# Two-layer streaming trunk on one core: GLU, HGRN2 output and the last expert quad's left halves moved ahead

## The chip, the cores and the metric

The kernel runs on one core of one Trainium2 chip. Its time is the device time of that core in microseconds. Three runs of the kernel before gave 740.82, 741.11 and 744.07 us, median 741.11 us. A core has TensorE (PE; its weight loads are shown as PEld), VectorE (DVE), ScalarE (ACT), GpSimd (POOL) and SyncE (SP), and 16 DMA engines that they share. Here SP issues nearly all transfers, in one queue and strictly in the order in which they are written.

## The reference

```python
h = x                                            # (1, 256, 1024) float32
for layer in range(2):
    hn = rmsnorm(h, norm_mix[layer])
    h = h + (mixer_ab if layer == 0 else mixer_cd)(hn, ...)
    h = h + hier_moe(rmsnorm(h, norm_ffn[layer]), ...)      # 32 experts, top-2 of one group
return rmsnorm(h, norm_final)

def mixer_cd(xn, ...):
    u, q, fg, ig, og = split(xn @ w_in)          # five parts of 512 columns
    y = s5(u);  z = gelu(y)
    y_s5 = z * sigmoid(z @ w_glu + b_glu)        # the GLU
    o = hgrn2(q, log_f(fg), k(fg), v=ig)
    o = head_rmsnorm(o, out_norm) * silu(og)
    return concat([y_s5, o]) @ w_out             # 1024 x 1024
```

An expert computes silu(x @ w_gate) * (x @ w_up) @ w_down with 256 hidden columns; each of its three matrices is 1 MB, and every expert's matrices are read.

## The kernel before

The 256 tokens are two blocks (b = 0, 1) of 128 rows of `H`. Weights pass through a ring of 12 slots of 1 MB, and some large tables that are free at the time serve as further homes (`spare`). The planner `take()` hands out slots in turn, and the load of a slot waits for the release `done[s]` of its previous use.

Layer 1's mixer reads its input projection in ten half units of 256 columns (`plan1`: u, f, q, i, g, two each). PE's order is written by hand: the first half of a unit, pieces of the S5 recurrence (`s5_in`, `s5_out`) and of the HGRN2 levels (`level`), then the second half. The last half unit, n = 9, is the second of the output gate g. After it come the HGRN2 output (L1930 to 1933, 24 matrix instructions), the GLU (L1921, 32 instructions), the transposes of the normalised heads (`head_transposes`, L1555), and then the output projection `out_parts` (L1544): four pairs of weight slots, each of 24 products of three kinds, since weight and input are split in a high and a low part (`split_hi` on ACT, `split_lo` on DVE; `mix_hi` and `mix_part` for the input, S5 rows in the first half of `MT1`, HGRN2 rows in the second). Pairs 0 and 1 need only the S5 rows. In the last pair the two blocks end one after the other, so that `add_out` (L904) adds block 0 while PE works on block 1.

The experts run in eight quads of four. A quad's products are gate and up (L1605, 64 instructions each), gather of the next quad (L1589), transposes (L1614, L1618), down (L1637, left and right 512 columns, 16 instructions each), copies of both halves to `Y` (L631, L633 on ACT), and combine (L1650: four products, left half for both blocks, then right half for both). For the last quad the down weights are loaded in halves, all left ones first. After the last quad `add_experts` (L1222) adds both halves of a block to `H`, and `norm` takes the squares of the whole row (L606), the root (L607), the reciprocal (L828) and the scaled row (L835, at the end of the kernel L839).

What orders the work around the change: each engine's queue is in order of writing; SP's queue after layer 1's mixer loads starts with the experts' matrices. I number them m: m = 4 to 7 are quad 0's up, 8 to 11 its down, 12 to 15 quad 1's gate, 16 to 19 its up, 20 to 23 its down. By `take()`, m = 7 reuses the slot of the last half unit, m = 11 that of the GLU weights, m = 12, 13, 15 and 19 those of the four output pairs, and m = 20 to 23 those of quad 0's gate. m = 9 waits for the HGRN2 output (`o_psum`), m = 10 for the head transposes (`hT_psum`), m = 14, 16 and 17 for the end of the output projection, m = 18 for the router's products.

Of the kernel before, what the change touches and what calls it, by code (L numbers as in the profile page):

```python
# [15 lines left out]
P = 128  # L16
# [49 lines left out]
def hybrid_trunk(nc, x, norm_mix, norm_ffn, norm_final, ab_w_in, ab_gate_bias, ab_head_norm,  # L66
# [5 lines left out]
    with ctx:  # L72
# [75 lines left out]
        def shaped(a, *shape):  # L148
            names = "abcd"[:len(shape)]
            if len(shape) == 1:  # L150
# [89 lines left out]
                 {6: ETf, 8: GTf, 9: high[2], 10: high[1], 14: SINf, 16: COSf, 17: high[0], 18: XTf}]  # L240
# [3 lines left out]
        squares = [squares[0], squares[1], squares[0], [arena[:, 0:D], arena[:, 3 * NH * T:4 * NH * T]], squares[1]]  # L244
# [85 lines left out]
        left_in = sem("left_in")  # L330
        act_step, dve_step, pool_step = sem("act_step"), sem("dve_step"), sem("pool_step")
# [74 lines left out]
        def _(sp):  # L406
# [12 lines left out]
            def free_spare(layer, m):  # L419
# [4 lines left out]
                elif home is SINf or home is COSf or home is high[0]:  # L424
# [169 lines left out]
        def _(act):  # L594
            a = Steps(act, act_step)
            sc = nc.scalar
            def norm(k):

                a.add(sc.activation(rms[:, 15:16], cst[:, 1:2], ACT.Sqrt))
                for b in range(NB):  # L600
                    j = 2 * k + b
                    if k == 0:
                        act.wait_ge(x_in[b], 16)
                    else:
                        act.wait_ge(h_ready, 2 * (k - 1) + b + 1)
# [16 lines left out]
            def moe(layer):  # L622
# [4 lines left out]
                def quad(i, sems, at, wait_gate, wait_down):  # L627
# [3 lines left out]
                    sc.activation(Y[:, 0:512], bank[0][:, :], ACT.Copy).then_inc(sems.of("y"), 1)  # L631
                    wait_down()
                    sc.activation(Y[:, 512:1024], bank[1][:, :], ACT.Copy).then_inc(sems.of("y"), 1)  # L633

                for i in range(NQ):
                    (_, _, g_n, g_done), (_, _, d_n, d_done) = [experts_of[layer][i][k][QE - 1] for k in (0, 2)]
                    quad(i, main, NQ * layer + i, lambda: act.wait_ge(g_done, g_n), lambda: act.wait_ge(d_done, d_n))
# [11 lines left out]
                with act.If(n_extra > 0):  # L649
                    with act.Fori(0, XQ) as i:  # L650
                        quad(i, extra[layer], i, lambda: act.wait_ge(*extra[layer].count("gate_psum", i)),
                             lambda: act.wait_ge(*extra[layer].count("down_psum", i)))

# [98 lines left out]
            for n, (kind, half, s, use) in enumerate(plan1):  # L752
# [10 lines left out]
                if n == 9:  # L763
                    for j in range(NH):
                        act.wait_ge(y_psum, j + 1)
                        sc.activation(uT[:, j, :].rearrange("p (k t) -> p t k", t=2), y_of(j), ACT.Gelu_apprx_tanh)\
                            .then_inc(gelu_ready, 1)
                act.wait_ge(done[s], use)
# [16 lines left out]
            for q in range(OUT1, OUT1 + 3):  # L785
                split_hi(q)
            for b in range(NB):
                act.wait_ge(o_psum, b + 1)
                sc.activation(HN1[:, b], bank[2 + b][:, :].rearrange("p (h e) -> p h e", e=DH), ACT.Copy)\
                    .then_inc(o_ready, 1)  # L790
            head_rms(1)
            for j in range(NH):
                if j < 2:
                    act.wait_ge(glu_psum, 1)
                else:
                    act.wait_ge(done[glu_at[0]], glu_at[1])
                sc.activation(glu_gate[:, j, :], bank[j // 2][:, (j % 2) * T:(j % 2 + 1) * T], ACT.Sigmoid,
                              bias=PT[:, 64 + j:65 + j]).then_inc(glu_sig, 1)
            act.wait_ge(ys5_ready, NH)
            mix_hi(MT1, MT1_hi, 0, NH)  # L800
# [6 lines left out]
            for q in range(OUT1 + 3, len(split)):  # L807
# [12 lines left out]
        def _(dve):  # L820
# [51 lines left out]
            def head_scale(k, hn, so):  # L872
# [4 lines left out]
                d.then(v.tensor_tensor(h8, h8, s5[:, 23, 0:8].unsqueeze(2).to_broadcast([P, NB * NH, DH]), ALU.mult))  # L877
                for b in range(NB):
# [16 lines left out]
            def add_out(first, s, use):  # L895

                for b in range(NB):
                    if b == 0:
                        dve.wait_ge(out_psum, first // 4 + 1)
                    else:  # L900
                        dve.wait_ge(done[s], use)
                    for n in range(2):
                        hv = H[:, b, n * 512:(n + 1) * 512]
# [250 lines left out]
            def moe(layer):  # L1154
# [47 lines left out]
                for i in range(NQ):  # L1202
# [777 lines left out]
```

## Time and profile before

| | |
|---|---|
| median of three runs | 741.11 us |
| the profiled execution | 744.37 us, its span 742.6 us |
| PE busy | 625.6 us (84%) |
| DVE busy | 297.1 us (40%) |
| ACT busy | 162.0 us (22%) |
| POOL busy | 96.3 us (13%) |
| read from HBM | 238.96 MB, 323 GB/s over the span |
| mean granted TensorE clock | 0.939 of full speed |

Times in the rows are microseconds from the start of the span, unless marked ns. The chain of waits is the work that ended last, followed back from the last instruction; a timeline lists instructions of one engine, merged when they are alike, with the idle time before them and what ended it in brackets. A window line gives the busy time of each engine in a stretch, the granted clock (1.00 is full speed, 0.50 half) and what the DMA engines did. fp32 products are shown as two instructions each.

### The profile page before, as it was taken

Reading aid. Unit: us, or ns where it says so; the run is one execution under the profiler, and the core shown is the slowest. Engines: PE = TensorE matmul, PEld = TensorE weight load, DVE = VectorE, ACT = ScalarE, POOL = GpSimd, SP = SyncE. Lnnn points to the kernel's source line nnn. Section 1 sums busy time; section 2 is a strip of 40 time slices with the busy share of each in tenths; the row PEclk is TensorE's granted clock in tenths of the full one; section 3 lists DMA queues with packets and bytes.
Section 4 is the critical chain, followed back from the end, with each engine's and each line's share of the span. In section 5 each row is a group of like instructions: output and inputs, shape, how many; then the busy total and the mean of one; then the engine's idle time right before and its main releaser. Section 6 shows DMA issues by size and latency. Waiting matters only on the chain.

```text
span 742.6 us, 13410 instructions
## 1 busy us (share of the span) xinstructions
PE 625.6 (84%) x5905; PEld 453.8 (61%) x5905; DVE 297.1 (40%) x698; ACT 162.0 (22%) x225; POOL 96.3 (13%) x65
## 2 busy tenths in 40 slices
PE   8999979999969587589699999889999676875974
PEld 6999977865525344346488787768755343442541
DVE  3802396671334254510319778646711110110102
ACT  4545344302200000030211134633100000000002
POOL 4786600000000000600000335000000000000000
PEclk9999999999998898899999999979999988979898
DMA  9989748769999999999992233755899999999992
GB/s 276 317 252 285 295 134 319 291 255 423 421 419 421 421 420 422 419 421 394 346 366 79 111 114 116 283 177 214 326 410 372 424 421 420 421 421 421 421 402 109
DMA packets 71383, 240.95 MB, mean 324 GB/s; under 512 B 15612, under 2 KB 40216, under 8 KB 47768
## 3 DMA queue, kind: packets, MB, share of 16 engines
q1 hardware_dynamic: 70168, 237.92, 82.7%
q10 hardware_dynamic: 1152, 2.11, 0.8%
q8 instruction: 50, 0.82, 0.4%
q14 instruction: 13, 0.11, 0.0%
HBM read 238.96 MB, written 1.05 MB: 323 GB/s over the span
## 4 chain that ended last, share of the span: by engine, by line
PE 47%; DMA 28%; DVE 14%; SPq 5%; ACT 2%; issue 2%; POOL 0%; POOLq 0%; DVEq 0%; ACTq 0%
DMA ring<-in_moe_w_up_dram 25%; PE pair L1605 10%; PE pair L1754 8%; PE pair L1516 5%; PE pair L1544 5%; PE pair L1637 3%; DMA ring<-in_moe_w_down_dram 3%; PE pair L1589 3%; SPq L460 2%; SPq L465 2%; PE bank L1544 2%; PE pair L1650 2%; PE pair L1519 1%; SPq L462 1%; PE pair L1838 1%
## 5 line engine op out<-in xcount | busy, mean ns | idle before, releaser
L1605 PE MATMUL pair<-ring,arena 128*32 128x256 f32 x1904 | 136.4, 432 | 67.6 <-DMA ring<-in_moe_w_up_dram 47.6
L1605 PEld LDWEIGHTS pair<-ring,arena 128*32 128x32 f32 x1904 | 77.4, 124 | 124.7 <-issue 96.6
L1189 DVE TENSOR_TENSOR arena<-arena,pair 128x256 f32<-128x256 f32 x16 | 6.7, 421 | 239.0 <-PE pair L1605 238.9
L1637 PE MATMUL pair<-ring,arena 128*32 128x512 f32 x464 | 58.6, 595 | 12.1 <-DMA ring<-in_moe_w_down_dram 4.3
L1589 PEld LDWEIGHTS pair<-arena,XN 128*128 128x128 f32 x512 | 58.4, 192 | 6.9 <-issue 5.8
L1589 PE MATMUL pair<-arena,XN 128*128 128x128 f32 x512 | 61.4, 278 | 1.0 <-DVE arena L1163 1.0
L1754 PE MATMUL pair<-hi_parts 128*128 128x256 f32 x208 | 60.1, 289 | 2.1 <-DVE arena L1320 2.1
L560 POOL TENSOR_TENSOR ring_lo<-ring,hi_parts 128x1024 fp32r<-128x1024 f32 x23 | 57.1, 2493 | 28.1 <-ACT hi_parts L686 27.8
L631 ACT ACTIVATE arena<-pair 128x512 f32<-128x512 f32 x16 | 9.6, 597 | 232.4 <-PE pair L1637 232.4
L686 ACT ACTIVATE hi_parts<-ring 128x1024 fp32r<-128x1024 f32 x42 | 43.8, 1054 | 41.0 <-PE pair L1754 19.4
L1754 PEld LDWEIGHTS pair<-hi_parts 128*128 128x128 f32 x208 | 40.6, 195 | 2.7 <-DVE arena L1320 2.3
L1754 PE MATMUL pair<-hi_parts,ring_lo 128*128 128x256 f32 x144 | 41.5, 288 | 0.0
L1754 PE MATMUL pair<-XT_lo,hi_parts 128*128 128x256 f32 x144 | 41.4, 288 | 0.0
L1637 PEld LDWEIGHTS pair<-ring,arena 128*32 128x32 f32 x464 | 16.9, 109 | 38.5 <-issue 27.0
L1516 PE MATMUL pair<-XT,ring 128*128 128x256 f32 x160 | 37.8, 394 | 0.0
L1181 DVE TENSOR_TENSOR arena<-pair,NW 128x512 f32<-128x512 f32 x32 | 21.9, 690 | 33.6 <-PE pair L1589 33.6
L1650 PE MATMUL pair<-arena 128*128 128x512 f32 x64 | 34.4, 618 | 0.0
L629 ACT ACTIVATE arena<-pair 128x256 f32<-128x256 f32 x16 | 6.1, 383 | 128.7 <-PE pair L1605 128.7
L1516 PEld LDWEIGHTS pair<-XT,ring 128*128 128x128 f32 x160 | 30.9, 197 | 5.2 <-issue 0.6
L1650 PE MATMUL bank<-arena 128*128 128x512 f32 x64 | 32.7, 592 | 0.0
L563 POOL TENSOR_TENSOR COS<-iota,s 128x2048 f32<-128x2048 f32 x1 | 3.6, 3608 | 213.3 <-DVE chmask L1150 213.3
L1544 PE MATMUL pair<-hi_parts,mix_parts 128*128 128x512 f32 x80 | 28.1, 417 | 2.9 <-DVE ring_lo L885 2.9
(439 smaller groups left out, 1021.3 us busy)
## 6 DMA issues: line engine op xcount, KB each, us to landing
ring<-in_moe_w_gate_dram SPq DMA_DIRECT2D x62, 1024.0 KB, 18.0
ring<-in_moe_w_up_dram SPq DMA_DIRECT2D x57, 1024.0 KB, 18.1
ring<-in_moe_w_down_dram SPq DMA_DIRECT2D x50, 1024.0 KB, 19.0
ring<-in_ab_w_in_dram SPq DMA_DIRECT2D x14, 1024.0 KB, 11.7
ring<-in_cd_w_in_dram SPq DMA_DIRECT2D x10, 1024.0 KB, 12.1
ring<-in_moe_w_down_dram SPq DMA_DIRECT2D x16, 512.0 KB, 14.8
ring<-in_ab_w_out_dram SPq DMA_DIRECT2D x4, 1024.0 KB, 9.5
arena<-in_moe_w_down_dram SPq DMA_DIRECT2D x4, 1024.0 KB, 6.9
```

Of the source, the lines that this page charges most:

```text
L460: sp.dma_start(columns(to, 0), columns(src(k, i * QE + r), 0)).then_inc(left_in, 16)
L465: sp.dma_start(columns(to, 1), columns(src(2, (NQ - 1) * QE + r), 1)).then_inc(landed, 16)
L560: pool.tensor_tensor(w_lo, w, w_hi.bitcast(F32), ALU.subtract).then_inc(lo_ready, 1)
L686: sc.activation(w_hi, w, ACT.Copy).then_inc(hi_ready, 1)
L1181: v.tensor_tensor(XG[:, 4 * g:4 * g + 4, :], bank[g][:, :].rearrange("p (c t) -> p c t", t=P), NW[:, 2 * layer + 1, 4 * g:4 * g + 4].unsqu ...
L1516: ins = mm(ps[g], w[:, c, g * P:(g + 1) * P], XT[:, c, :], start=c == 0, stop=c == KC - 1)
L1544: ins = mm(bank[first + 2 * bb + n][:, :], m, w[:, cut_n], start=start and k == 0 and j == 0, stop=stop and k == 1 and j == 2)
L1589: ins = mm(bank[c // 4][:, (c % 4) * P:(c % 4 + 1) * P], xc[:, b, c, :], S[:, b], start=b == 0, stop=b == NB - 1)
L1605: ins = mm((up_ps if k else gate_ps)[cols_of[r], :], XG[:, c, cols_of[r]], w[:, c, :], start=c == 0, stop=c == KC - 1)
L1637: ins = mm(bank[n][cols_of[r], :], HT[:, c, cols_of[r]], w[:, c, n * 512:(n + 1) * 512], start=c == 0, stop=c == 1)
L1650: ins = mm(bank[4 + 2 * b + n][:, :], Q[:, b], Y[:, n * 512:(n + 1) * 512], start=start, stop=stop)
L1754: ins = mm(ps[g], wt, xs, start=cx == 0 and m == 0, stop=cx == KC - 1 and m == 2)
```

## The change

Five things are changed.

1. In layer 1's mixer PE does the GLU and the HGRN2 output between the two halves of the last half unit. The GLU's sums go to banks 6 and 7. ACT's splits of the first three output weights, the sigmoids, the copies of the HGRN2 output, the high part of the S5 rows and the heads' root come ahead of the copy of the last half unit; DVE's order is changed to suit.
2. The output projection begins with its S5 pair as soon as the S5 rows are split; the head transposes stand between the first and the second pair. The Silu of the output gate and the multiplication by it stand ahead of these transposes.
3. In the last pair of both output projections block 1's left half is finished ahead of its right half, and added on its own.
4. In the last quad of both layers the left halves are combined, added to `H` and squared before the right down weights are waited for; an Identity activation forms scale times sum plus epsilon, which the later root takes as its bias. After the right weights only the right halves are combined, added and squared.
5. Three of layer 1's spare homes are dealt out anew: m = 14 goes to `high[0]`, which waits for the head transposes only; m = 16 and 17 go to SIN and COS, which still wait for the end of the projection.

The branch for overflowing experts is adapted too; it is not taken with these inputs' counts in the profiled execution (no line of it has an instruction).

```diff
         spare = [{8: GTf, 9: high[1], 10: high[2], 14: SINf, 16: COSf, 17: high[0], 18: XTf},
-                 {6: ETf, 8: GTf, 9: high[2], 10: high[1], 14: SINf, 16: COSf, 17: high[0], 18: XTf}]
+                 {6: ETf, 8: GTf, 9: high[2], 10: high[1], 14: high[0], 16: SINf, 17: COSf, 18: XTf}]
...
@@ ScalarE, norm(k): only the right half is squared here @@
+                    if k in (2, 4):
+                        a.then(sc.activation(squares[k][b][:, 512:], H[:, b, 512:], ACT.Square,
+                                             accum_out=stat[:, j:j + 1]))
+                        sc.activation(rms[:, j:j + 1], stat[:, j:j + 1], ACT.Sqrt, bias=rms[:, 8 + k + b:9 + k + b],
+                                      scale=1.0 / D).then_inc(rms_ready, 1)
+                        continue
...
+            def left_squares(layer):
+                k = 2 * layer + 2
+                for b in range(NB):
+                    j = 8 + k + b
+                    act.wait_ge(left_added, NB * layer + b + 1)
+                    a.then(sc.activation(squares[k][b][:, 0:512], H[:, b, 0:512], ACT.Square,
+                                         accum_out=stat[:, j:j + 1]))
+                    a.then(sc.activation(rms[:, j:j + 1], stat[:, j:j + 1], ACT.Identity, bias=cst[:, 0:1],
+                                         scale=1.0 / D))
...
                     sc.activation(Y[:, 0:512], bank[0][:, :], ACT.Copy).then_inc(sems.of("y"), 1)
+                    if last:
+                        left_squares(layer)
                     wait_down()
...
@@ ScalarE, layer 1's mixer, n == 9, ahead of the copy of the last half unit @@
+                    for q in range(OUT1, OUT1 + 3):
+                        split_hi(q)
+                    for j in range(NH):
...
+                        sc.activation(glu_gate[:, j, :], bank[6 + j // 2][...], ACT.Sigmoid, ...)
+                    for b in range(NB):
+                        act.wait_ge(o_psum, b + 1)
+                        sc.activation(HN1[:, b], bank[2 + b][...], ACT.Copy).then_inc(o_ready, 1)
+                        if b == 0:
+                            act.wait_ge(ys5_ready, NH)
+                            mix_hi(MT1, MT1_hi, 0, NH)
+                    head_rms(1)
...
             sc.activation(SO1, SO1, ACT.Silu).then_inc(so_ready, 1)
-            for q in range(OUT1, OUT1 + 3):
-                split_hi(q)
...
+            split_hi(OUT1 + 3)
...
@@ VectorE, add_out: the last two 128x512 additions wait one by one @@
                     for n in range(2):
+                        if b == 0:
+                            dve.wait_ge(out_psum, first // 2 + 1)
+                        elif n == 0:
+                            dve.wait_ge(out_psum, first // 2 + 2)
+                        else:
+                            dve.wait_ge(done[s], use)
...
@@ VectorE, end of moe(layer): left halves first, right halves with h_ready @@
+                for b in range(NB):
+                    dve.wait_ge(left_acc, NB * layer + b + 1)
+                    add_experts(b, 0).then_inc(left_added, 1)
                 n_extra = dve.value_load(xid[0:1, XB:XB + 1], min_val=0, max_val=XB)
...
                 for b in range(NB):
                     dve.wait_ge(main.of("acc_psum"), NB * layer + b + 1)
-                    add_experts(b).then_inc(h_ready, 1)
+                    add_experts(b, 1).then_inc(h_ready, 1)
...
@@ VectorE, layer 1's mixer, after a_full @@
+            for q in range(OUT1, OUT1 + 3):
+                split_lo(q)
+            for j in range(NH):
+                dve.wait_ge(glu_sig, j + 1)
+                v.tensor_tensor(MT1[:, j, :], uT[:, j, :], glu_gate[:, j, :], ALU.mult).then_inc(ys5_ready, 1)
+            def o_wait(b):
+                if b == 1:
+                    mix_part(3, MT1, MT1_hi, MT1_lo, 0, NH)
+                dve.wait_ge(o_ready, b + 1)
+            head_squares(HN1, SQ1, o_wait)
...
             gate_weight(SO1)
...
+            head_gate(HN1, SO1)
+            split_lo(OUT1 + 3)
             mix_part(4, MT1, MT1_hi, MT1_lo, NH, 2 * NH)
...
@@ TensorE, last quad @@
+                def last_down(at, weights, wait_loaded, finish):
+                    def signal(ins, b, n):
+                        ins.then_inc(main.of("acc_psum") if n else left_acc, 1)
+                    pe.wait_ge(*main.count("ht", at))
+                    keep_warm(WARM, bank[1])
+                    pe.wait_ge(left_in, 16 * QE * (layer + 1))
+                    down_half(0, main, weights, finish)
+                    pe.wait_ge(*main.count("q", at))
+                    combine_half(0, main, at, False, True, signal)
+                    for r in range(QE):
+                        wait_loaded(2, r)
+                    down_half(1, main, weights, finish)
+                    combine_half(1, main, at, False, True, signal)
...
@@ TensorE, layer 1's mixer, between the two halves of the last half unit (n == 9) @@
+                if n == 9:
+                    pe.wait_ge(gelu_ready, NH)
+                    glu(0)
+                    glu(1).then_inc(glu_psum, 1)
+                    glu(2)
+                    glu(3).then_inc(done[glu_at[0]], 1)
+                    hgrn_out()
                 project(halves_of(bank[n % 2]), s, use, kind not in "ig", (1,))
...
-            head_transposes(1, HN1, 2)
             pe.wait_ge(mix_lo_ready, 3)
             for n, (pair, s, use) in enumerate(outs1):
+                if n == 1:
+                    head_transposes(1, HN1, 2)
                 if n == 2:
                     pe.wait_ge(mix_lo_ready, 4)
                 out_parts(4, pair, s, use, OUT1 + 2 * n, n == 0, n == 3)
```

## Rows read from the trace of the kernel before

**Rows 1.** Page, part 2: GB/s moved in 40 slices of 18.6 us.

```profile
GB/s 276 317 252 285 295 134 319 291 255 423 421 419 421 421 420 422 419 421 394 346 366 79 111 114 116 283 177 214 326 410 372 424 421 420 421 421 421 421 402 109
```

**Rows 2.** Windows: stretch, length; busy us per engine (instructions); PEclk, DMA share, GB/s.

```profile
150.00:155.00 5.00, 5.00 (x74) 3.85 (x76) 3.15 (x10) 0.00 (x0) 0.00 (x0) 1.00 0.15 62
...
525.00:530.00 5.00, 5.00 (x80) 3.60 (x82) 3.69 (x12) 0.00 (x0) 0.00 (x0) 1.00 0.55 226
```

**Rows 3.** Timeline of SP's queue, layer 1: start, us, line, transfer, count.

```profile
469.25 0.33 SPq L462 DMA_DIRECT2D ring<-in_moe_w_up_dram  x1
...
471.92 11.99 SPq L462 DMA_DIRECT2D arena<-in_moe_w_down_dram  x2
...
530.39 1.96 SPq L462 DMA_DIRECT2D ring<-in_moe_w_down_dram  x4
```

**Rows 4.** Chain of waits, layer 1's mixer: start, us, what.

```profile
465.56 3.67 PE pair L1519 x16
...
471.16 1.06 ACT arena L784
472.22 2.84 ACT hi_parts L686 x3
...
484.61 1.23 DVE mix_parts L889
...
485.88 2.93 PE pair L1544 x6
...
508.31 2.81 PE bank L1544 x12
...
511.14 1.29 DVE H L904 x2
```

**Rows 5.** Timeline of PE, same stretch; [idle before <- releaser].

```profile
471.73 7.07 PE L1921 MATMUL pair<-arena,ring 128*128 128x256 f32 x32
481.59 1.97 PE L1555 MATMUL pair<-ident,arena 128*128 128x128 f32 x8 [2.79 <-DVE arena L880]
```

**Rows 6.** Timeline of ACT, same stretch.

```profile
461.69 1.24 ACT L766 ACTIVATE arena<-bank 128x256 f32<-128x256 f32 x4
...
469.87 1.28 ACT L784 ACT_TABLE_LOAD   x1
...
479.95 1.56 ACT L797 ACTIVATE arena<-pair,PT 128x256 f32<-128x256 f32 x4
```

**Rows 7.** Timeline of DVE, same stretch.

```profile
466.15 1.46 DVE L1460 COPY arena<-arena 32x128 f32<-32x128 f32 x8
472.25 1.23 DVE L893 TENSOR_TENSOR arena<-arena,hnw 128x1024 f32<-128x1024 f32 x1 [4.64 <-ACT arena L784]
...
482.05 1.42 DVE L1471 TENSOR_TENSOR arena<-arena 128x256 f32<-128x256 f32 x4
```

**Rows 8.** Timeline of PE, end of layer 0's experts.

```profile
351.63 1.92 PE L1637 MATMUL pair<-ring,arena 128*32 128x512 f32 x16
355.15 1.93 PE L1637 MATMUL pair<-ring,arena 128*32 128x512 f32 x16 [1.60 <-DMA ring<-in_moe_w_down_dram]
357.01 1.13 PE L1650 MATMUL pair<-arena 128*128 128x512 f32 x2
...
365.39 3.62 PE L1503 MATMUL pair<-ident,XN 128*128 128x128 f32 x16 [4.68 <-DVE XN L835]
```

**Rows 9.** Timeline of ACT, same stretch.

```profile
353.62 0.60 ACT L631 ACTIVATE arena<-pair 128x512 f32<-128x512 f32 x1 [13.33 <-PE pair L1637]
```

**Rows 10.** Timeline of DVE, same stretch.

```profile
361.09 1.28 DVE L1222 TENSOR_TENSOR H<-H,bank 128x512 f32<-128x512 f32 x2
```

**Rows 11.** Timeline of PE, end of layer 1's experts.

```profile
725.44 1.92 PE L1637 MATMUL pair<-ring,arena 128*32 128x512 f32 x16
729.08 1.93 PE L1637 MATMUL pair<-ring,arena 128*32 128x512 f32 x16 [1.71 <-DMA ring<-in_moe_w_down_dram]
```

**Rows 12.** Timeline of DVE, end of the kernel.

```profile
738.23 1.28 DVE L839 SCALAR_TENSOR_TENSOR XN<-H,rinv,ET 128x1024 f32<-128x1024 f32 x1
```

More of the change, by code:

```diff
@@ L330, in hybrid_trunk @@
         left_in = sem("left_in")
+        again = [sem(f"again{layer}") for layer in range(2)]
+        left_acc, left_added = sem("left_acc"), sem("left_added")
         act_step, dve_step, pool_step = sem("act_step"), sem("dve_step"), sem("pool_step")
@@ L423, in free_spare @@
                     sp.wait_ge(logit_psum, layer + 1)
-                elif home is SINf or home is COSf or home is high[0]:
+                elif home is SINf or home is COSf or (layer == 0 and home is high[0]):
                     _, s, n = (outs0, outs1)[layer][-1]
@@ L626, in moe, with quad @@
                 sc.activation(e2, e2, ACT.Exp).then_inc(rt_act, 1)
[L627 removed]
+                def quad(i, sems, at, wait_gate, wait_down, last=False):
                     wait_gate()
@@ L806, in _ @@
             mix_hi(MT1, MT1_hi, NH, 2 * NH)
-            for q in range(OUT1 + 3, len(split)):
+            for q in range(OUT1 + 4, len(split)):
                 split_hi(q)
@@ new lines, in products @@
+                def products(b, n, k):
+                    t, cut_n = slice(b * P, (b + 1) * P), slice(n * 512, (n + 1) * 512)
+                    _, w_lo, w_hi = parts_of(q + k)
+                    m_hi, m_lo = mt_hi[:, 2 * pair + k, t], mt_lo[:, 2 * pair + k, t]
+                    for j, (m, w) in enumerate(((m_hi, w_hi), (m_lo, w_hi), (m_hi, w_lo))):
+                        ins = mm(bank[first + 2 * b + n][:, :], m, w[:, cut_n],
+                                 start=start and k == 0 and j == 0, stop=stop and k == 1 and j == 2)
+                    return ins
@@ new lines, in out_parts @@
+                for k in range(2):
+                    pe.wait_ge(out_lo_ready, q + k + 1 - LATE)
+                    for b in ((0,) if stop else range(NB)):
+                        for n in range(2):
+                            ins = products(b, n, k)
+                    if not stop:
+                        ins.then_inc(half_used if k == 0 else done[s], 1)
+                if stop:
+                    ins.then_inc(out_psum, 1)
+                    for n in range(2):
+                        for k in range(2):
+                            ins = products(1, n, k)
+                        ins.then_inc(out_psum if n == 0 else done[s], 1)
@@ new lines, in combine_half, with down @@
+                def combine_half(n, sems, at, start, stop, signal):
+                    pe.wait_ge(*sems.count("y", at, n))
+                    for b in range(NB):
+                        ins = mm(bank[4 + 2 * b + n][:, :], Q[:, b], Y[:, n * 512:(n + 1) * 512],
+                                 start=start, stop=stop)
+                        signal(ins, b, n)
+                def down(sems, at, weights, wait_loaded, finish):
+                    pe.wait_ge(*sems.count("ht", at))
+                    for r in range(QE):
+                        wait_loaded(2, r)
+                    for n in range(2):
+                        down_half(n, sems, weights, finish)
```

191 lines of the change are left out of this document (77 added, 114 removed).

## The prediction

> **What bounds the kernel now.** I read the page first, then windows, SP's queue, the chain of waits, and single engines. The reader should see two regimes. In the experts' stages the DMA engines move about 420 GB/s for slice after slice [rows 1], so the last landing is set by when that stream starts and by its bytes. In layer 1's mixer they move 79 to 283 GB/s: all slots are full and SP waits for PE to free them. What starts the stream of layer 1 is therefore PE: in 525 to 530 us the DMA engines work at 0.55 of their share, and at 530.39 SP issues the four loads m = 20 to 23, which reuse the slots of quad 0's gate [rows 2, 3]. Layer 0 is alike, with a nearly idle stretch at 150 to 155 us [rows 2]. So a microsecond taken from PE's path ahead of quad 0 moves the whole stream of that layer, and the last landing, by a microsecond. Between the stages (355 us) DMA is never idle, but the next thing PE needs there has landed, so there the path runs over the tail of the last quad, which begins with PE released by a down weight [rows 8].
>
> The path through the mixer's end [rows 4] is: last half unit to 469.2, ACT's copy, table load, Silu and three splits to 475.1, a DVE row to 485.84, then the output projection 485.88 to 511.12, then 1.29 us of adding. PE meanwhile does the HGRN2 output and the GLU, idles 2.79 us, transposes, idles again [rows 5]. That is the hole which the change attacks.
>
> **Part 1 and 2: GLU and HGRN2 output ahead, projection early.** PE's new order from 465.56, all work that exists today: GLU 7.07 us [rows 5], to 472.6; HGRN2 output, the time between the half unit's end 469.23 and the GLU's start 471.73 [rows 4, 5], 2.5, to 475.1; last half 3.67 [rows 4], to 478.8. Now the question is whether the S5 rows are ready.
> - Gelus end at 462.9 [rows 6], 2.6 us before PE gets to the GLU, so PE does not stand there. Three splits by ACT (2.84 us) [rows 4] end at 465.8, the sigmoid's table load of 1.28 [rows 6] at 467.1, before the first GLU sums (469.1).
> - The last sigmoids (four take 1.56) [rows 6] follow the GLU's end: 473.4. DVE is free at 467.6 [rows 7], does three low parts (1.23 each, the shape of the last DVE step in [rows 4]) by 471.3, and multiplies by 473.8 (four take 1.42) [rows 7]. ACT copies HGRN2 block 0, then the high part of the S5 rows (1.06, an activation of that size in [rows 4]) by 475.3; DVE, after block 0's squares, makes their low part by 476.8.
> - So the S5 half is ready at 476.8, and PE comes at 478.8: 2 us of slack, no wait.
>
> The first pair: 24 products at 2.81/12 = 0.234 us [rows 4], 5.6, to 484.4. The heads must be ready then. ACT copies the half unit by 479.6, loads the table (1.28), Silu 1.06: 482.0 [rows 4, 6]. DVE multiplies by the norm's weights 1.23 [rows 7] and two halves at 0.65 (1.29/2) [rows 4]: 484.5. That is a dead heat with 484.4. The eight transposes took 1.97 in a half-clock stretch [rows 5]; here I take about half, 1.0, since PE comes to them without idling; bounds 1.0 to 2.0. Then 72 products, 16.9: to 502.3. The weights' fourth split is done by 485.8 and the HGRN2 rows by 488.6, needed at 488.2 for the second half of pair 1 (the split) and 491.1 (the rows), so neither waits. Against 511.12 that is **8.8 us**. Of it about 2.7 is clock: before, the first six products took 2.93 us [rows 4], after PE had idled, where full speed gives 1.4, and some more followed. If the projection still begins slow, 2.7 comes back.
>
> What the moves queue up: the last half unit's slot is free at 478.8, not 469.2, so m = 7 (469.25 in [rows 3]) and all behind it in SP's queue go out 9.6 us later; m = 10, which today waits until 483.5 in the pair of [rows 3] that begins at 471.92, goes at 485.4. Quad 0 needs m = 7 around 518 us and m = 8 to 11 around 530; at 2.5 us per MB (1.05 MB at 420 GB/s) [rows 1] five loads from 478.8 are in by 495. Cost nothing, cover 20 us. The new homes (part 5) send m = 14 and 15 out some microseconds earlier into an idle stretch; since m = 20 waits for PE anyway, worth 0.
>
> **Part 3.** The adding after the last product is one 128x512 instead of two: 1.29 - 0.65 = **0.65 us**, in layer 1 and again in layer 0, where the form is the same. Both lead to the router and so to the stream.
>
> **Part 4, layer 0's tail.** Today: left down ends 353.5 [rows 8], its copy 354.2 [rows 9], PE idle until the right weights (355.15), right down to 357.08, then four combines, additions, squares, root, scale: the transposes start at 365.39 [rows 8]. Changed: the left combine starts at 354.3 and takes 1.06 + 0.86 (the spacing of the first and later ones, first from [rows 8]) to 356.1. That is past the landing, so right down starts **0.95 late** and ends at 358.05. Copy 0.60 [rows 9] to 358.75, now bare; two right combines, the second ending 360.8; one addition 0.64 (half of a pair) [rows 10] to 361.5; half a square 0.60 (a 512-wide activation) [rows 9] and 0.2 for the read of its sum, a root 0.3, reciprocal and scale as now 0.95, and 0.3 of PE's start: 363.85. Gain **1.5 us**. The left squares must be through by 358.1: two times about 1.0 after 356.1 and 357.0 ends at 358.0, just so. Bounds: 0 gain if ACT needs a table for them that today's trace does not show between Silu and Copy (1.28 each) [rows 6]; 3.0 if PE keeps its clock over the shorter idle (16 transposes took 3.62 after 4.68 of idle) [rows 8].
>
> **Layer 1's tail.** The same from 725.44 [rows 11]: left down to 727.4, copy 728.0, left combine to 729.9, against a landing that lets PE start at 729.08; 0.8 late. Down, copy, combine, add end at 735.3, squares and root at 736.4; but the two final scalings of 1.28 run one behind the other, the second ending at 738.35 instead of 739.5 [rows 12]. Gain **1.15 us**.
>
> **Sum.** 8.8 + 0.65 + 0.65 + 1.5 + 1.15 = 12.75 us. The profiled execution goes from 744.4 (span 742.6) to 731.6; it stood 3.3 us over the median, and I take the difference off the median: 741.1 - 12.8 = **728.3 us**.
>
> A rule against this change: by the Trainium skill, "ScalarE: Activation LUTs", section "What ACT_TABLE_LOAD costs", a switch of set costs a drain of about 1.38 us on top of the 1.28 us load. Here the Silu begins at 471.16, 0.01 us after the load of 469.87 ends [rows 4, 6]; by that rule the sum would be about 11.4.
>
> **Rivals.**
> - *ScalarE or VectorE late* (0.06). Silu's chain and pair 0 end together, so any delay there is paid in full: with 1.4 us more in it, 729.7. For: slack zero by my sum; against: every duration is from a row.
> - *Cold projection and bare table loads* (0.10). The projection starts at half clock (2.7), and the left squares cost a table load in each tail (1.3 twice, of which layer 0's and layer 1's both count): 741.1 - 12.8 + 5.3 = 733.6. For: PE fell to half clock after 2.79 us of idle; against: PE has no hole in the new order.
> - *Stream not moved* (0.04). If layer 1's stream were bound by its bytes from earlier on, only the last tail would count: 740.0, no change. Against it: 0.55 of share at 525 us [rows 2].
> - *Slower: the whole projection at half clock* (0.02). At 2.93/6 = 0.49 us per product [rows 4] 96 products take 46.9 instead of 25.2 us, at transposes of 2.0: the mixer ends at 527.7, 16.6 later than today, and with the other terms the kernel takes 754. It decides from 12.8/(0.49 - 0.234) = 50 slow products. Nothing in the trace holds the clock down while PE is busy.
> - *It does not do what it says*: GLU waits for something late, and the half unit stands behind it. The only waits are gelus (462.9) and a complete A (467.6) [rows 7], both met; counted in the first rival.
>
> **Chances and range.** Forecast 0.78, then as above; these sum to 1. The range takes in the forecast with its bounds (clock kept in the tails, 2 x 1.5 lower, of which I grant most; the spread of runs, 1 us) and the first two rivals: 724.5 to 733.6. A change of 0.5% (3.7 us), about what a measurement of this kernel can tell from none, means below 737.4: faster 0.94, same 0.04, slower 0.02.
>
> **What would show it.** PE without a hole of over 0.5 us between 460 and 502, the clock at 1.00 there, the first output product near 478.8 less the earlier shift of 2.1; the S5 low part written about 2 us ahead of it; transposes starting within 0.3 us of pair 0's end. SP's issue of m = 20 to 23 near 518.7 and the last landing near 717. In both tails left combines ending about 1 us after the right weights land, and no table load between the two copies. The forecast is wrong if any of these holes stays, or if the interval from the stream's start to the last landing grows.

## The result, and the profile after

| | median us | range, runs | profiled execution | its span |
|---|---|---|---|---|
| before | 742.59 | 740.82 to 744.4, 4 | 744.37 | 742.6 |
| after | 734.92 | 733.85 to 735.8, 4 | 734.94 | 733.2 |

The ratio is 0.990, 95% interval 0.987 to 0.9931: faster by 5 to 10 us. 12.8 had been forecast, and 734.9 lies above the range's end of 733.6. Four things account for that: one term of the sum did not arrive, one was too large, the output came late, which had no term, and the difference was taken off a low median.

**What arrived: the mixer.** Timeline of PE after the change, layer 1 (start, us, line, what, count). It answers to [rows 4, 5]:

```profile
460.56 3.69 PE L1573 MATMUL pair<-ring,XT 128*128 128x256 f32 x16
...
465.44 7.17 PE L1968 MATMUL bank<-arena,ring 128*128 128x256 f32 x32
472.45 1.05 PE L1980 MATMUL pair<-arena 128*128 128x128 f32 x8
...
475.13 3.62 PE L1573 MATMUL pair<-ring,XT 128*128 128x256 f32 x16
...
484.16 1.04 PE L1613 MATMUL pair<-ident,arena 128*128 128x128 f32 x8
...
501.79 2.10 PE L1557 MATMUL pair<-ident,H 128*128 128x128 f32 x16
```

None of these rows has an idle time in brackets. The GLU, the HGRN2 output and the last half unit run back to back, the output projection begins at 478.40 instead of 485.88, and the transposes take 1.04 us (1.97 before). The windows show PE busy all the time at the full clock:

```profile
460.00:500.00 40.00, 40.00 (x377) 33.98 (x368) 24.78 (x39) 23.98 (x32) 0.00 (x0) 1.00 0.70 275
```

Timeline of DVE (it answers to [rows 7]): the low part of the S5 half, the norm's weights, the two head halves, and the one addition that is left after the last product:

```profile
475.50 1.22 DVE L926 TENSOR_TENSOR mix_parts<-arena,hi_parts 128x1024 fp32r<-128x1024 f32 x1
...
481.78 1.23 DVE L930 TENSOR_TENSOR arena<-arena,hnw 128x1024 f32<-128x1024 f32 x1 [1.92 <-ACT arena L832]
483.05 1.29 DVE L917 TENSOR_TENSOR arena<-arena 128x512 f32<-128x512 f32 x2
...
501.98 0.69 DVE L943 TENSOR_TENSOR H<-H,bank 128x512 f32<-128x512 f32 x1 [0.71 <-PE bank L1591]
```

The S5 half is ready at 476.7, 1.7 us before PE comes. The heads are ready at 484.3, the dead heat that was forecast, and PE did not have to wait. ACT's rows carry the same stretch. The Silu starts 0.01 us behind its table load, as in [rows 4, 6], and that load 0.02 us behind the copy before it, so the further 1.38 us of the prediction's rule against the change show nowhere:

```profile
478.78 0.60 ACT L830 ACTIVATE arena<-pair 128x512 f32<-128x512 f32 x1 [0.41 <-PE pair L1573]
479.40 1.28 ACT L832 ACT_TABLE_LOAD   x1
480.69 1.06 ACT L832 ACTIVATE arena<-arena 128x1024 f32<-128x1024 f32 x1
```

SP's queue has m = 7 at 478.78, as forecast (478.8), and m = 20 to 23 9.75 us earlier than the last of [rows 3]:

```profile
478.78 0.33 SPq L464 DMA_DIRECT2D ring<-in_moe_w_up_dram  x1
...
520.64 1.96 SPq L464 DMA_DIRECT2D ring<-in_moe_w_down_dram  x4
```

**What did not arrive: layer 0's tail.** PE's timeline of the same places as [rows 8]:

```profile
350.74 1.92 PE L1684 MATMUL pair<-ring,arena 128*32 128x512 f32 x16
353.47 1.10 PE L1695 MATMUL pair<-arena 128*128 128x512 f32 x2 [0.81 <-ACT arena L650]
354.41 1.02 PE L1695 MATMUL bank<-arena 128*128 128x512 f32 x2
355.36 1.92 PE L1684 MATMUL pair<-ring,arena 128*32 128x512 f32 x16
358.14 1.12 PE L1695 MATMUL pair<-arena 128*128 128x512 f32 x2 [0.86 <-ACT arena L654]
359.10 1.02 PE L1695 MATMUL bank<-arena 128*128 128x512 f32 x2
365.68 3.68 PE L1557 MATMUL pair<-ident,XN 128*128 128x128 f32 x16 [5.55 <-issue]
```

and the DVE row that makes block 0's input for those transposes:

```profile
361.31 0.75 DVE L868 TENSOR_SCALAR XN<-H,rinv 128x1024 f32<-128x1024 f32 x1
```

The chain did get shorter: block 0 of XN is ready at 362.06, with right down at its time of before (355.15). But PE starts at 365.68, 3.6 us later, and the profile gives the idle time to "issue": PE waits for nothing that the profile shows. In the kernel before it was the same, and could have been read there. Its row, with that of the transposes in [rows 8]:

```profile
362.92 0.75 DVE L835 TENSOR_SCALAR XN<-H,rinv 128x1024 f32<-128x1024 f32 x1
```

Block 0 was ready at 363.67, PE waits for each block by itself, and still all sixteen transposes began at 365.39. The releaser that the timeline names there (DVE) is only the last semaphore before them.

ACT's timeline of this tail shows the squares of the left halves between two copies, without a table load:

```profile
352.73 0.60 ACT L650 ACTIVATE arena<-pair 128x512 f32<-128x512 f32 x1 [13.28 <-PE pair L1684]
355.33 0.63 ACT L624 ACTIVATE XT<-H 128x512 f32<-128x512 f32 x1 [2.00 <-DVE H L1258]
...
357.49 0.60 ACT L654 ACTIVATE arena<-pair 128x512 f32<-128x512 f32 x1
```

**The end.** Timelines of PE, DVE and ACT's queue (they answer to [rows 11, 12]):

```profile
715.80 1.92 PE L1684 MATMUL pair<-ring,arena 128*32 128x512 f32 x16
...
720.42 1.92 PE L1684 MATMUL pair<-ring,arena 128*32 128x512 f32 x16
```

```profile
727.76 1.28 DVE L872 SCALAR_TENSOR_TENSOR XN<-H,rinv,ET 128x1024 f32<-128x1024 f32 x1
```

```profile
727.68 2.16 ACTq L848 DMA_DIRECT2D out_dram<-XN  x2
```

Right down begins 4.62 us behind left down, 3.64 before. From the last scaling's start to the span's end it takes 5.4 us, 4.4 before; the two output issues take 2.16 us here and 1.74 in the kernel before.

### The profile page after: what moved, and what is told of

Its sections match the earlier page's. It is cut to its first block, busy times and chain, and to the rows that moved or that the text cites. A ratio compares the mean times of both kernels' runs of the same rounds, so it can differ in the third digit from the quotient of the medians.

```text
span 733.2 us, 13426 instructions
## 1 busy us (share of the span) xinstructions
PE 623.8 (85%) x5905; PEld 452.1 (62%) x5905; DVE 296.9 (40%) x698; ACT 164.4 (22%) x237; POOL 96.3 (13%) x65
## 4 chain that ended last, share of the span: by engine, by line
PE 48%; DMA 31%; DVE 13%; issue 2%; ACT 2%; SPq 2%; POOL 1%; ACTq 0%; DVEq 0%; POOLq 0%
DMA ring<-in_moe_w_up_dram 31%; PE pair L1663 11%; PE pair L1829 8%; PE pair L1570 5%; PE pair L1591 5%; PE pair L1684 3%; PE pair L1647 2%; SPq L464 2%; PE bank L1591 2%; PE pair L1695 2%; PE pair L1573 1%; PE pair L1913 1%; PE pair L1992 1%; DVE XT L883 1%; PE bank L1968 1%
## 5 line engine op out<-in xcount | busy, mean ns | idle before, releaser
L1663 PE MATMUL pair<-ring,arena 128*32 128x256 f32 x1904 | 138.7, 438 | 64.7 <-DMA ring<-in_moe_w_up_dram 45.4
L1570 PE MATMUL pair<-XT,ring 128*128 128x256 f32 x160 | 36.3, 383 | 0.0
## 6 DMA issues: line engine op xcount, KB each, us to landing
ring<-in_ab_w_out_dram SPq DMA_DIRECT2D x4, 1024.0 KB, 10.3
```

The source lines that it names most:

```text
L1570: ins = mm(ps[g], w[:, c, g * P:(g + 1) * P], XT[:, c, :], start=c == 0, stop=c == KC - 1)
L1663: ins = mm((up_ps if k else gate_ps)[cols_of[r], :], XG[:, c, cols_of[r]], w[:, c, :], start=c == 0, stop=c == KC - 1)
```

## How the traces are compared

One execution differs from the next by up to 3 us before most of the change is reached (of its parts only part 3's addition in layer 0 lies ahead): layer 0's stream (SP's issue of m = 20 to 23) begins between 154.28 and 157.42 us. So I compare intervals between marks, read from the timelines: **S0**, that issue in layer 0; **RD**, right down's first product; **T**, the transposes behind the experts; **U**, the S5 products that follow the first projection; **S1**, the issue of m = 20 to 23 in layer 1; and the last scaling's start. All in us. "Branch" is explained with the first experiment.

```
kernel                     S0    S0-RD   RD-T   T-U    S0-U   U-S1   S1-scaling  scaling-end
before                   156.38  198.77  10.24  18.37  227.4  146.63   207.84      4.37
before, hinted           154.31  197.98   8.57  18.42  225.0  146.84   207.78      4.40
  second time            157.42  198.27   8.57  18.62  225.5  146.40   207.85      4.37
before, branch out       154.34  198.09   8.57  18.42  225.1  146.85   207.74      4.39
before, kept warm        155.84  198.10  10.31  19.42  227.8  143.36   207.77      4.40
part 4 alone             154.31  198.93  10.29  18.96  228.2  146.39   207.12      5.70
part 4 alone, hinted     154.93  200.06   9.54  18.28  227.9  144.15   207.12      4.42
without part 4           154.28  199.31  10.16  18.43  227.9  136.98   208.16      4.38
without part 4, hinted   154.34  197.98   8.57  18.21  224.8  136.25   207.82      4.43
after                    155.77  199.59  10.32  19.64  229.6  135.32   207.12      5.44
after, again             155.23  199.02  10.32  19.01  228.4  136.97   208.14      5.91
after, hinted            155.79  199.58   6.75  18.42  224.8  136.96   207.52      4.38
  second time            155.84  199.77   6.75  17.21  223.7  136.96   207.65      4.42
after, branch out        154.29  198.62   6.76  18.42  223.8  137.18   207.65      4.38
```

The marks scatter too, by the clock. It drops to its lower level for short stretches, and where such a stretch falls moves 1 to 2 us from one interval to its neighbour. The trace of the change has 19.64 ahead of U and 135.32 behind it, where four others with the new mixer have 136.96 to 136.98 behind it; the trace of part 4 alone, hinted, has 144.15 with the mixer of before, where the others have 146.6.

## The experiments

The theory after the comparison, **jump**: at the end of each layer's experts PE reads a count and branches over the loop for overflowing experts, which never runs with these inputs. The code behind it is far away and has to be fetched, and the fetch, not the chain of squares and scalings, sets when the transposes start. The rivals: **cold**, PE restarts late after any idle time, or the clock takes back what is gained; and **tail**, part 4's own cost (right down late, three more ACT operations on the path) eats its gain.

**1 and 2. The branch taken out, after and before.** PE's wait for the count, its read and the loop are left out (DVE, ACT and POOL keep theirs), which leaves the results as they are with these inputs.

```
-                pe.wait_ge(route_ready, layer + 1)
-                n_extra = pe.value_load(xid[0:1, XB:XB + 1], min_val=0, max_val=XB)
-                with pe.If(n_extra > 0):
-                    ...
```

> The changed kernel, but PE neither loads the number of overflow blocks nor has the branch with their work (left out; it was never taken). The changed kernel had PE idle 5.55 us at the end of layer 0's experts although the scaled rows were ready at 362.06 and 363.02. Theory JUMP (PE waits for code after jumping over the skipped body): the transposes start within 0.5 us of the first scaled row, near 362.4 instead of 365.68, the mixer runs about 3.3 us earlier, and the time falls from 734.9 to 731 to 732. Rival COLD (PE restarts slowly after any idle, or the wait itself is slow): transposes stay near 365.5, time 734.9 as in the changed kernel.

> The kernel before, with the same cut on PE alone (overflow work left out). Its first scaled row was ready at 363.67 and its second at 365.04, transposes began for both at 365.39. JUMP: the first eight transposes start near 364.0, the second eight still wait for 365.1, so only about 1 us is gained, 741 to 742 against a median of 742.6. COLD: nothing moves, start stays at 365.4.

After without it: 728.6 us, ratio 0.9804 (0.977 to 0.9837), 6.3 us under the whole change. Before without it: 740.62, ratio 0.997 (0.9948 to 0.9993). PE's timeline, after and before:

```profile
359.67 3.13 PE L1557 MATMUL pair<-ident,XN 128*128 128x128 f32 x16 [1.99 <-DVE XN L868]
```

```profile
361.00 3.53 PE L1503 MATMUL pair<-ident,XN 128*128 128x128 f32 x16 [3.01 <-DVE XN L835]
```

Now the transposes start 0.06 us behind block 0's row, in both kernels. RD to T falls from 10.3 to 6.76 us after, and from 10.24 to 8.57 before. So the branch cost 1.7 us before and 3.6 after: it was a floor under both chains, at 10.3 us, and the shorter one had more to lose. Cold falls: nothing else was changed and the gain is there. The times fell by more than the 3 to 4 us expected from jump: 3.6 of the 6.3 us are this interval and 1.1 to 1.5 the late output (below), and the rest is within the scatter of the marks.

The fetch itself can be seen in the DMA views. Packets of 16 KB pass in an instruction queue, q8 (a line gives packets, MB, and the share of the 16 engines in so short a window). These are the views of 362.70:362.80 before, 363.00:363.10 after, 356.9:357.0 in experiment 3 and 361.8:361.9 in experiment 11:

```profile
q8 instruction: 1, 0.02, 69.6%
q8 instruction: 1, 0.02, 70.3%
q8 instruction: 1, 0.02, 70.1%
q8 instruction: 1, 0.02, 69.6%
```

In the six traces with the unhinted branch the transposes start 2.6 to 2.7 us behind the start of such a packet, and in both traces without the branch none passes between right down and the transposes (nothing of q8 in 348 to 359). Where the hint works, the packet passes earlier, 3.9 to 5.2 us ahead of the transposes, and they start when their input is there. Why the packet of the unhinted branch goes some 7.6 us behind right down's start, though behind that start the last combine ends 0.8 us earlier after the change than before, stays open.

**3. The whole change, with the branch hinted.** All the work stays. The target of the branch is announced ahead of the last quad's down.

```
+                        hint_at = pe.mark_branch_hint_location()
                         last_down(at, weights, wait_loaded, finish)
 ...
-                with pe.If(n_extra > 0):
+                more, past = f"more{layer}", f"past{layer}"
+                pe.br_cond(n_extra <= 0, on_true=past, on_false=more).branch_hint(hint_at)
+                with nc.body(more, valid_engines=[pe.engine]):
 ...
+                    pe.br(past)
+                nc.switch_bb(past)
```

> The changed kernel with all its work, but the branch is written as a compare whose taken side is the code behind the body, and a prefetch hint for it stands ahead of the last quad's down products, some 11 us before the branch. JUMP: PE's start moves as in the kernel without a branch, less the register load: transposes near 362.8, time 731 to 732.5. COLD, or the hint does nothing: 734.9.

729.38 us, 0.9819 (0.979 to 0.9848). The transposes come as without the branch:

```profile
362.12 3.47 PE L1557 MATMUL pair<-ident,XN 128*128 128x128 f32 x16 [1.99 <-DVE XN L868]
```

That singles out the fetch: wait, register read and branch are all executed, and the target was announced. The branch is also written in another form; experiment 11 has the same form and still waits, so the form is not what cures it. This agrees with the Trainium skill, "Runtime: NRT & Kernel Launch", section "Instruction fetch mechanics": a taken branch whose target is outside the window already fetched breaks the sequential prefetch and stalls the engine. Its price here, 10.3 - 6.75 = 3.6 us beyond the chain, is this trace's.

**4, 5 and 6. The parts apart.** Part 4 alone, the whole change again, and parts 1, 2, 3 and 5 alone. Each takes from the diff above only its functions:

```
 part 4 alone: last_down, down_half, combine_half, left_squares, add_experts(b, n), the Square of 512 in norm
 without it:   glu, hgrn_out, head_gate, ACT's and DVE's order in the mixer, out_parts, add_out, the new homes
```

> The kernel before with part 4 alone (left halves of the last quad combined, added and squared early; squares at the end in XT), mixers as before. My forecast for this part was 1.5 us in layer 0 and 1.15 at the end, 2.65 in all (ratio 0.9964). JUMP: layer 0's 1.5 does not arrive, only the last tail's 0.9 (ratio 0.9988). Rival CLOCK (the gain arrives, but a colder TensorE clock in the next unit eats it by chance): transposes start 1.5 us earlier than in the kernel before and the unit behind them is slower.

> The changed kernel once more, beside the others on one chip, to have all ratios from the same conditions. Ratio 0.990 as before; PE again idle some 5.5 us at the end of layer 0's experts, transposes near 365.7 in the scale of the first trace.

> Parts 1, 2, 3 and 5 alone; the last quad as in the kernel before. Theory JUMP: the tail part brought nothing in layer 0 (PE's restart is set by the jump), so this kernel is as fast as the whole change or faster: 9.8 in the mixer plus 0.6 of layer 0's projection, 742.7 - 10.4 = 732.3, ratio 0.986. My forecast's step (tail worth 2.65) says it must be slower than the whole change by 2.65, ratio 0.9935.

Part 4 alone took 743.9 us, 1.0018 (0.9997 to 1.0039): no gain, a little slower if anything. The whole change took 734.92 again, 0.9887 (0.9863 to 0.9911), and without part 4 it took 732.97, 0.9858 (0.9825 to 0.9891). The intervals of the last two overlap; what speaks against part 4 is that it points the same way in both pairs (+1.2 against the median of before in the same comparison, and +1.95 us) and that the marks say why. Part 4 alone:

```profile
358.99 0.16 DVE L859 RECIPROCAL rinv<-rms 128x1 f32<-128x1 f32 x1 [0.25 <-ACT rms L611]
359.19 0.75 DVE L866 TENSOR_SCALAR XN<-H,rinv 128x1024 f32<-128x1024 f32 x1
```

Block 0 is ready at 359.94 and PE starts at 363.53 behind 5.52 us of idle time. S0 to RD is 199.37 us on average over the seven traces that have part 4, 198.36 over the seven that have not: right down comes 1.0 late on average, though the two groups overlap (198.62 to 200.06 against 197.98 to 199.31). RD to T gives nothing back, since the branch holds it at 10.3.

**7. The clock's share of the mixer.** The kernel before, with filler products on either side of its transposes, so that PE does not idle before the projection.

```
             glu(3).then_inc(done[s], 1)
+            keep_warm(10, bank[7])
             head_transposes(1, HN1, 2)
+            keep_warm(10, bank[7])
             pe.wait_ge(mix_lo_ready, 3)
```

> The kernel before with ten products of ones by ones before the head transposes and ten behind them, in PE's two holes ahead of the output projection; results are thrown away. If 2.7 us of the mixer's gain is clock, as my forecast has it, the 96 products take 22.4 instead of 25.2 us at a granted clock of 1.00 and the ratio is 0.9965. If the clock has nothing to do with idling, the projection still starts at 0.43 to 0.49 us per product and nothing is gained.

Windows of this kernel's projection and of that before, the same 96 products:

```profile
484.00:506.50 22.50, 22.32 (x96) 18.07 (x97) 8.77 (x9) 8.87 (x10) 0.00 (x0) 1.00 0.44 164
```

```profile
485.90:511.10 25.20, 25.20 (x98) 20.25 (x99) 8.64 (x8) 8.92 (x11) 0.00 (x0) 0.88 0.41 154
```

At the full clock the projection takes 22.3 us and not 25.2. So of the mixer's 9.65 about 3 are clock, as my 2.7 had it. U to S1 is 143.36, 3.3 less than the usual 146.6, but the interval proves less than the window: part 4 alone, hinted, comes to 144.15 without a filler, and of the 3.3 us 1.0 comes back as a longer T to U (19.42). The expected gain of 0.35% is not in the times: 741.65 us, 0.9985 (0.9967 to 1.0003).

**8 and 12. The kernel before, hinted,** run twice. The edit is that of experiment 3, with the mark ahead of the last quad's `down`.

> The kernel before with the prefetch hint alone. JUMP: its transposes start when the first scaled row is there, 1.3 us earlier than 365.39, and as in the kernel without the branch (ratio 0.997) the time falls by 1 to 2 us. If the hint's gain in the changed kernel was something else than the jump, it would be 5 us here too.

> The kernel before with the branch hinted, a second time: its first times lay between 737.2 and 744.9 with a median of 741.5, 0.6 below before, although its trace starts the transposes 4.5 us earlier. Jump theory with a full gain: 3 to 4 below before, 738 to 739. Rival (what is gained at the transposes is given back behind them in most executions): again 741.5, with the same two clusters, and the granted clock lower in the slower ones.

741.52 us, 0.9984 (0.9955 to 1.0012), and 740.34, 0.9968 (0.9945 to 0.9991); the median of the 21 runs is 741.5. RD to T is 8.57 in both traces, as with the branch taken out, and S0 to U falls by 2.4. The second median lies between what jump (738 to 739) and its rival (741.5) had. The first of these traces starts the transposes at 360.86, 4.5 us before the kernel before, which I first took for the hint's gain. It is not: 2.1 of the 4.5 lie ahead of S0, where the hint has no part, 0.8 between S0 and right down, and only 1.7 between right down and the transposes. The second trace shows what that is. Its windows (PE's busy time comes first, its clock third from the end):

```profile
60.00:70.00 10.00, 10.00 (x66) 9.35 (x65) 3.24 (x9) 6.33 (x10) 5.59 (x3) 0.83 0.96 299
110.00:120.00 10.00, 8.15 (x33) 6.64 (x34) 9.06 (x10) 3.99 (x6) 0.00 (x0) 0.83 0.77 311
140.00:150.00 10.00, 9.52 (x71) 9.41 (x71) 7.53 (x38) 2.61 (x4) 0.00 (x0) 0.83 1.01 424
```

In the trace of experiment 8 the clock of the first two is 1.00, that of the third 0.86, and S0 lies at 154.31 instead of 157.42. The same kernel loses some 1.5 us in each such dip (3.1 us of S0 in two), in one execution and not in the next.

**9, 10 and 11. The parts with the hint,** beside experiment 12 on one chip, another than that of experiments 1 to 8: the whole change, that without part 4, and part 4 alone. The edit is that of experiment 3.

> The whole change with PE's branch hinted, repeated beside three others for a comparison on one chip. Jump theory: as in the first such run, 729.4 (728.3 to 731.2), 0.982 of before. If that first run was a lucky one, it lies near the whole change without the hint, 734.9.

> Parts 1, 2, 3 and 5 with PE's branch hinted, without part 4. It tells what part 4 is worth once the jump no longer covers it. Jump theory (part 4's layer-0 gain was only hidden by the fetch): 1.5 to 2.6 above the whole change with the hint, so 731 to 732. Rival (part 4 is worth nothing in itself, because the clock or the late right down take it back): equal to the whole change with the hint within 0.7. In the trace, transposes about 2 us later than with part 4, behind a VectorE row in both.

> Part 4 alone with PE's branch hinted. Jump theory: 1.5 to 2.6 below the kernel before with the same hint (741.5 at its first run), so 739 to 740. Rival as above: within 0.7 of it. If the hint is worth as much here as in the whole change (5.5), it is 738.4, against 743.9 without the hint.

| | with its branch | hinted |
|---|---|---|
| before | 742.5 | 741.52; 740.34 |
| with part 4 alone | 743.9 | 741.15, 0.9981 (0.9959 to 1.0002) |
| with the other parts | 732.97 | **729.72**, 0.983 (0.9807 to 0.9852) |
| with all | 734.92; 734.92 | 729.38; 732.33, 0.9871 (0.985 to 0.9893) |

The whole change hinted took 732.33 this time, and its interval does not meet that of experiment 3 (729.38). Whether that was a low draw or the chips differ is not settled; all ten runs have a median of 731.5. Against the unhinted 734.92 the hint is worth 3.4 us by the ten and 5.5 by the runs on the same chip. Without part 4 it is 729.72, where the jump theory had 731 to 732. So part 4 brings nothing that the times show, even with the branch out of the way: here the whole change is 2.6 slower than without it, with intervals that just meet. The expectation for it missed, and so did that for part 4 alone, 739 to 740 against 741.15. The marks do show a small gain: S0 to U is 224.1 on average over the three traces with part 4 and the fetch gone, 225.1 over the four without part 4, and S1 to the last scaling 207.5 against 207.85. That is 1.4 us, of the order of what one clock dip takes (the second trace of the hinted change, with 17.21 from T to U, gives 0.4 of it), and five or six runs do not settle it.

Part 4 alone with the hint is the odd one. Its transposes:

```profile
364.53 3.54 PE L1539 MATMUL pair<-ident,XN 128*128 128x128 f32 x16 [4.77 <-issue]
```

The idle time is 4.77 and not 1.99, RD to T 9.54: here the announcement bought only 0.8 us of fetch. The instruction packet, at 361.8 to 361.9, lies 2.7 us ahead of the transposes, as in the kernels without a hint. Why it went early in three kernels and hardly in this one stays open; a hint has to be looked up in the trace of each build.

**The late output.** Scaling to end is 5.4 to 5.9 us in the three traces that have part 4 and an unhinted branch, and 4.4 in the eleven others. ACT's row in the second trace of the change, against 1.74 where it is short:

```profile
728.61 2.65 ACTq L848 DMA_DIRECT2D out_dram<-XN  x2
```

In these three traces a 16 KB packet of the instruction queue starts 5.0 to 5.4 us before the end, beside these issues; in the others the last one lies about 6.0 us or more before it, or there is none. That ACT waits for its own code there fits, but no run tests it by itself, and why this goes away when PE's branch is hinted or taken out is open.

## Why the prediction was wrong

- **Parts 1, 2 and 3 in layer 1, 8.8 + 0.65 us: held.** U to S1 fell from 146.6 to 137.0, 9.65 us between the traces that are alike in their clock (11.3 in the trace of the change itself, 1.7 of it a dip that fell ahead of U), with its links near their forecasts: PE at 478.4 (478.8), heads 484.3 (484.5), transposes 1.04 (1.0), SP's issue 520.64 (518.7; the gain missing in layer 0 is in that difference).
- **Part 3 in layer 0, 0.65: held.** S0 scatters over 3 us, but the interval from SP's issue at the end of layer 0's projection to S0 does not, where the clock is alike. It is 19.62 us in the two traces without part 3 that have no dip in it, and 19.01 to 19.04 in the six with it; with a dip there, 20.6 (five traces) and 20.01 (one). That is 0.6 in both. Its ends before and after:

```profile
136.76 0.33 SPq L462 DMA_DIRECT2D SIN<-in_moe_w_gate_dram  x1
...
156.38 3.41 SPq L462 DMA_DIRECT2D ring<-in_moe_w_down_dram  x4
```

```profile
136.73 0.33 SPq L464 DMA_DIRECT2D SIN<-in_moe_w_gate_dram  x1
...
155.77 3.41 SPq L464 DMA_DIRECT2D ring<-in_moe_w_down_dram  x4
```

- **Part 4, layer 0's tail, gain 1.5: the step that failed.** Its working was sound up to the rows: right down 0.95 late (1.0 measured), and the chain behind it shorter (10.24 to 6.75 with the fetch gone, of which 1.8 is part 4's and 1.7 the fetch's; the prediction had the chain at 7.75, 1.0 too long). What failed is "and 0.3 of PE's start". I took PE to start 0.3 behind the last input, and read its 4.68 us of idle time in [rows 8] as a wait for DVE, as the row says. The row for block 0, at 363.67, spoke against it. The branch's fetch held PE to 10.3 us after right down in both kernels, so the lateness was paid and the gain was not: 228.7 against 227.7 from S0 to U in the three traces each that have the branch unhinted, 1.0 slower (0.45 of it ahead of right down and 0.46 behind T, where the clock has a part). That is 2.5 us from the sum.
- **Part 4, layer 1's tail, gain 1.15: mis-sized.** S1 to the last scaling fell by 0.4 on average. Left down to right down is fixed at 4.62 us with the left combine between them; without part 4 right down starts when its weights have landed. I had it 0.8 late; S1 to right down is 200.13 us on average with part 4 and 198.70 without, 1.4 late, and 1.8 behind it comes back. On top came 1.0 to 1.5 us of late output, which had no term at all.
- **Taking the difference off the median 741.1: 1.4 us.** The median of 23 runs of the kernel before in the last comparison is 742.5; three runs gave 741.1.

By the marks: 9.65 + 0.6 - 1.0 + 0.4 - 1.3 = 8.35, where the times have 7.7 (5.1 to 9.7). Of the rivals, table loads for the left squares and a cold projection did not happen; that their price, 733.6, lands near the result is chance. "Nothing in the trace holds the clock down while PE is busy" does not hold. The first of these windows of the kernel before shows 0.83 with PE busy for all of its 10 us, the second a piece of it at half clock, and a scatter of 1.5 us a dip is wider than the 1 us I gave it:

```profile
60.00:70.00 10.00, 10.00 (x66) 9.35 (x65) 3.24 (x9) 6.33 (x10) 5.59 (x3) 0.83 0.88 263
65.10:68.30 3.20, 3.20 (x18) 3.20 (x16) 1.95 (x6) 2.35 (x6) 1.47 (x1) 0.50 0.99 371
```

The version to keep is the change without part 4, with the branch hinted: 729.72 us, 1.7% under before. The times do not tell it apart from the better of the two series of the whole change hinted (729.38; the other has 732.33). That the whole change without the branch took 728.6, near the prediction's 728.3, does not bear out the sum: it holds 1.7 us of fetch that the kernel before paid as well and the sum did not count, and its base was 1.4 too low.

## What to carry to other kernels

Where an engine sits idle ahead of an instruction, compare that instruction's start with the end of the row that makes its input, block by block; if they are microseconds apart, the chain to it is not what bounds it, and shortening the chain pays nothing. Here a branch over code that never runs was such a floor, and in three of four kernels a cheap one to move. Compare traces between marks inside the program and not from its start, and take the baseline from enough runs.

## What the runs showed of the hardware

- A taken branch of PE held the next products to 10.16 to 10.32 us behind right down's start in all six traces that have it unhinted, with 4.6 to 5.6 us of idle time behind the last combine; they start 2.6 to 2.7 us behind the start of a 16 KB packet of the instruction queue. Announcing the target took it away in three kernels and not in a fourth.
- ACT's Square and Identity on the left half run between two copies, 0.63 and 0.29 us each, with no table load among them in any trace with part 4. A table load took 1.28 us, with 0.02 us of idle time ahead of it and 0.01 behind it.
- PE's clock dropped to half for a short stretch (0.50 in 65.10 to 68.30 us of the kernel before) after PE had been busy without a gap from 40 us on; the window of 60 to 70 us has 0.83 in one execution of the hinted kernel before and 1.00 in another.
